# RMS norm factors taken on all partitions: one product of ones instead of column sums and a spread

### Which function is being tuned?

```python
def rmsnorm(x, w):
    xf = x.astype(jnp.float32)
    y = xf * lax.rsqrt(jnp.mean(xf * xf, axis=-1, keepdims=True) + EPS)
    return (y * w.astype(jnp.float32)).astype(x.dtype)

...
    x = x + jnp.concatenate([o_a, o_b], axis=-1) @ w_out
    h = rmsnorm(x, norm2_w)
    u = causal_dwconv(h @ w_up, ffn_conv_w)
    gate, up = u[..., :D_FF], u[..., D_FF:]
    x = x + (jax.nn.silu(gate) * up) @ w_down
...
    return rmsnorm(x, final_norm_w)
...
    h = rms_norm(x, norm1_g[l])
...
    x = x + jnp.einsum('bsc,cd->bsd', mix, w_out[l])
    h = rms_norm(x, norm2_g[l])
```

### Which lines change?

For the eight norms `cols` becomes one product of a tile of ones by the partial sums of 512 tokens, so that every partition holds all 512 sums. VectorE scales them and adds EPS while reading PSUM, ScalarE takes the root of 512 columns in place, and VectorE takes the reciprocal in four pieces of 128 columns (`diag`). The stage `spread`, with its four products and ScalarE's copy, is gone, and with it one "|" of the chain. The figures of the stage model follow: `cols` 0.15 to 0.7 and `diag` 0.8 to four times 0.82. Group means, variances of the convolution's norm and the output's norms stay as they were.

```diff
-VECTOR_US = {"prep": 1.28, "high": 0, "unit": 0.45, "cdiag": 0.8, "diag": 0.8, "cols": 0.15, "cvar": 0.15, "mean": 0.15, "var": 0.15,
+VECTOR_US = {"prep": 1.28, "high": 0, "unit": 0.45, "cdiag": 0.8, "diag": 0.82, "cols": 0.7, "cvar": 0.15, "mean": 0.15, "var": 0.15,
...
     def factor(self, r):
 
         late = ["|"] if r in (F_A + 1, F_B + 1) else []
-        return ["|"] + late + [("cols", r), "|", ("diag", r), "|"] + late + [("spread", r)]
+        return ["|"] + late + [("cols", r), "|"] + [("diag", r, i) for i in range(4)]
...
                 elif name == "cols":
                     act.wait_ge(s["q_v"], count("q_v", *stage))
-                    A(small[:, 16:20], small[:, 8:12], ACT.Sqrt).then_inc(s["q_sd"], 1)
-                elif name == "spread":
-                    r = a_
-                    act.wait_ge(s["q_spread"], count("q_spread", *stage))
...
-                    A(rinv[:], PS[:, bank_of[stage][0], :], ACT.Copy).then_inc(s["q_R"], 1)
...
+                    A(rinv[:], rinv[:], ACT.Sqrt).then_inc(s["q_sd"], 1)
...
                 elif name == "cols":
                     dve.wait_ge(s["q_cols"], count("q_cols", *stage))
-                    root_in(small[:, 8:12], bank, 1.0 / D, "q_v")
+                    r = a_
+                    if r in (F_A + 1, F_B + 1):
+                        dve.wait_ge(s["x_done"], count("x_done", "fx", r - 1, KT - 1))
+                    elif r:
+                        dve.wait_ge(s["h_x"], count("h_x", "ax", r - 1, KT - 1))
+                    TS(rinv[:], PS[:, bank, :], 1.0 / D, EPS, ALU.mult, ALU.add).then_inc(s["q_v"], 1)
                 elif name == "diag":
                     dve.wait_ge(s["q_sd"], count("q_sd", "cols", a_))
-                    V_.reciprocal(small[:, 24:28], small[:, 16:20]).then_inc(s["q_diag"], 1)
+                    part = rinv[:, stage[2] * 128:stage[2] * 128 + 128]
+                    V_.reciprocal(part, part).then_inc(s["q_R"], 1)
                 elif name == "ax":
                     r, k = stage[1:]
-                    dve.wait_ge(s["q_R"], count("q_R", "spread", r))
+                    dve.wait_ge(s["q_R"], count("q_R", "diag", r, 3))
...
                 elif name == "cols":
                     pe.wait_ge(s["q_acc"], count("q_acc", "acc", a_, KT - 1))
-                    token_sums(sums(a_), stage, "q_cols")
-                elif name == "spread":
-                    pe.wait_ge(s["q_diag"], count("q_diag", "diag", a_))
-                    along_tokens(small[:, 24:28], stage, "q_spread")
+                    over_partitions(sums(a_), stage, "q_cols")
```

More of the change, by code:

```diff
@@ L67 @@
     "silu": ("f_silu",), "fin": ("a_f", "a_hi"), "low": ("a_lo",), "ffn2": ("r_relu",), "fin2": ("a_hi",),
-    "sq": ("q_sq",), "acc": ("q_acc",), "cols": ("q_cols", "q_v", "q_sd"), "diag": ("q_diag",),
-    "spread": ("q_spread", "q_R"), "ax": ("h_x", "h_hi"), "al": ("h_lo",), "fx": ("x_done",), "v": ("v_gelu",),
+    "sq": ("q_sq",), "acc": ("q_acc",), "cols": ("q_cols", "q_v", "q_sd"), "diag": ("q_R",),
+    "ax": ("h_x", "h_hi"), "al": ("h_lo",), "fx": ("x_done",), "v": ("v_gelu",),
     "turn": ("v_turned", "v_copied"), "mean": ("v_neg",), "dev": ("v_ssq",), "var": ("q_v", "q_sd"),
@@ L77 @@
 FREES = {"out": "x_done", "group": "x_done", "gate": "u_evac", "up": "u_evac", "v": "v_gelu", "u": "u_gelu", "sig": "g_sig",
-         "val": "g_ready", "ffn2": "r_relu", "cols": "q_v", "spread": "q_R", "turn": "v_copied", "mix": "m_b",
+         "val": "g_ready", "ffn2": "r_relu", "cols": "q_v", "turn": "v_copied", "mix": "m_b",
          "cmean": "c_cen", "cvar": "q_v", "cnorm": "c_n", "fcols": "q_v", "fturn": "fin_evac", "gturn": "gate_set",
          "gbias": "gate_set"}
-VECTOR_US = {"prep": 1.28, "high": 0, "unit": 0.45, "cdiag": 0.8, "diag": 0.8, "cols": 0.15, "cvar": 0.15, "mean": 0.15, "var": 0.15,
+VECTOR_US = {"prep": 1.28, "high": 0, "unit": 0.45, "cdiag": 0.8, "diag": 0.82, "cols": 0.7, "cvar": 0.15, "mean": 0.15, "var": 0.15,
              "inv": 0.15, "fcols": 0.15, "finv": 0.15, "fturn": 1.25, "spread": 0, "sq": 0, "turn": 0, "dev": 0, "sig": 0,
@@ L111, in put @@
         self.vector_us += VECTOR_US.get(name, PASS_US)
-        if name in ("cols", "spread", "turn", "mix", "cmean", "cvar", "cnorm", "fcols", "gturn", "gbias"):
+        if name in ("cols", "turn", "mix", "cmean", "cvar", "cnorm", "fcols", "gturn", "gbias"):
             n = len(self.shared)
@@ L1140, in _ @@
             taps_done, inner = 0, 0
-            last_spread = 0
+            last_sum = 0
             for stage in dense.order:
@@ L1177, in _ @@
                     act.wait_ge(s["x_done"], x_ready(r, k))
-                    if k == 0 and last_spread:
-                        act.wait_ge(s["q_spread"], last_spread)
+                    if k == 0 and last_sum:
+                        act.wait_ge(s["q_cols"], last_sum)
                     if k == 0 and r == N_A2:
@@ L1191, in _ @@
                     act.wait_ge(s["q_v"], count("q_v", *stage))
-                    A(small[:, 16:20], small[:, 8:12], ACT.Sqrt).then_inc(s["q_sd"], 1)
-                elif name == "spread":
-                    r = a_
-                    act.wait_ge(s["q_spread"], count("q_spread", *stage))
[L1197 to L1200, removed]
-                    A(rinv[:], PS[:, bank_of[stage][0], :], ACT.Copy).then_inc(s["q_R"], 1)
-                    if r not in (N_A, N_A2):
-                        last_spread = count("q_spread", *stage)
+                    A(rinv[:], rinv[:], ACT.Sqrt).then_inc(s["q_sd"], 1)
+                    if a_ not in (N_A, N_A2):
+                        last_sum = count("q_cols", *stage)
                 elif name == "ax":
```

### What does the profiler show before the change?

How to read it: one execution, slowest core, us unless ns; L and a number is a source line. 1 busy time by engine, 2 the same in 40 slices (tenths; PEclk the granted TensorE clock), 3 DMA queues, 4 the chain that set the end, 5 groups by cost and what they waited for, 6 DMA issues and landing times.

```text
span 2530.8 us, 35213 instructions
## 1 busy us (share of the span) xinstructions
PE 2468.8 (98%) x13946; PEld 2030.2 (80%) x13946; DVE 1510.8 (60%) x2468; ACT 1096.2 (43%) x1772; POOL 57.5 (2%) x114
## 2 busy tenths in 40 slices
PE   6999999999999999999999999999999999999997
PEld 5888877787788888888888788787887888888886
DVE  4224546666366766656669844575888646655555
ACT  4123237777545444446444443444443424333332
POOL 0000000000000011000000000000000000000000
PEclk9999999999999999999999999999999999999998
DMA  5322330110345555565435454423223332333331
GB/s 197 100 92 90 122 116 20 60 60 19 116 126 169 198 197 189 196 208 183 138 96 184 153 187 135 152 82 97 86 81 97 104 100 83 117 105 95 100 100 58
DMA packets 318502, 304.36 MB, mean 120 GB/s; under 512 B 10255, under 2 KB 277892, under 8 KB 318212
## 3 DMA queue, kind: packets, MB, share of 16 engines
q1 hardware_dynamic: 302276, 239.73, 32.1%
q0 software_dynamic: 14976, 58.20, 5.6%
q10 hardware_dynamic: 1088, 4.19, 0.4%
HBM read 244.41 MB, written 57.67 MB: 119 GB/s over the span
## 4 chain that ended last, share of the span: by engine, by line
PE 89%; DVE 5%; ACT 2%; issue 2%; DMA 1%; DVEq 0%; POOLq 0%; POOL 0%; ACTq 0%; SPq 0%
PE PS L2067 15%; PE PS L2069 14%; PE PS L2068 14%; PE PS L1744 11%; PE PS L2084 7%; PE PS L2085 7%; PE PS L2086 7%; PE PS L1892 3%; PE PS L2026 1%; PE PS L1878 1%; PE PS L2002 1%; PE PS L2014 1%; DVE cg L1694 1%; DVE x L1591 1%; PE PS L1807 1%
## 5 line engine op out<-in xcount | busy, mean ns | idle before, releaser
L2067 PE MATMUL PS<-hh,wh 128*128 128x512 f32 x1728 | 677.8, 392 | 2.6 <-DVE hl L1564 1.8
L2069 PE MATMUL PS<-hh,wl 128*128 128x512 f32 x1728 | 673.4, 390 | 0.0
L2068 PE MATMUL PS<-hl,wh 128*128 128x512 f32 x1728 | 673.1, 390 | 0.0
L943 ACT ACTIVATE wh<-raw 128x1024 fp32r<-128x1024 f32 x352 | 366.6, 1055 | 486.3 <-PE PS L2086 344.7
L1295 DVE TENSOR_TENSOR wl<-raw,wh 128x1024 fp32r<-128x1024 f32 x286 | 346.2, 1222 | 277.4 <-ACT wh L943 277.2
L1591 DVE TENSOR_TENSOR x<-x,PS 128x512 f32<-128x512 f32 x432 | 293.1, 684 | 174.2 <-PE PS L2086 173.1
L2067 PEld LDWEIGHTS PS<-hh,wh 128*128 128x128 f32 x1728 | 324.9, 188 | 72.1 <-DVE hl L1564 3.6
L2069 PEld LDWEIGHTS PS<-hh,wl 128*128 128x128 f32 x1728 | 324.7, 188 | 68.2
L2068 PEld LDWEIGHTS PS<-hl,wh 128*128 128x128 f32 x1728 | 324.9, 188 | 66.8 <-issue 0.5
L2084 PE MATMUL PS<-fh,wh 128*128 128x512 f32 x864 | 343.0, 397 | 10.3 <-DVE x L1591 8.5
L2085 PE MATMUL PS<-fl,wh 128*128 128x512 f32 x864 | 337.6, 391 | 0.0
(11 more groups left out here) (293 smaller groups left out, 2550.6 us busy)
## 6 DMA issues: line engine op xcount, KB each, us to landing
raw<-in_w_ff SPq DMA_DIRECT2D x128, 512.0 KB, 4.1
raw<-in_w_up SPq DMA_DIRECT2D x88, 512.0 KB, 4.3
wl_s<-wl POOLq DMA_DIRECT2D x66, 512.0 KB, 5.4
wl<-wl_s SPq DMA_DIRECT2D x66, 512.0 KB, 3.5
raw<-in_w_in SPq DMA_DIRECT2D x60, 512.0 KB, 3.9
raw<-in_w_down SPq DMA_DIRECT2D x44, 512.0 KB, 5.6
raw<-in_w_out SPq DMA_DIRECT2D x32, 512.0 KB, 3.9
qkvz_s<-st POOLq DMA_DIRECT2D x16, 512.0 KB, 2.9
```

Source lines behind the costliest of these rows:

```text
L943: A(whs(slot), raw[:, k % 2], ACT.Copy).then_inc(s["w_hi"], 1)
L2067: mm(bank, wh[:, k % 4, cut], hh[:, kk, span(a_)], start=kk == 0, stop=False)
L2068: mm(bank, wh[:, k % 4, cut], hl[:, kk, span(a_)], start=False, stop=False)
L2069: last = mm(bank, wl[:, k % 4, cut], hh[:, kk, span(a_)], start=False, stop=kk == KT - 1)
```

### How long did it take before?

| what | value |
|---|---|
| median of 3 runs | 2531.78 us (2530.27 to 2531.98) |
| the profiled execution's own time | 2532.64 us |
| its span in the profile | 2530.8 us |
| mean granted clock of TensorE | 0.993 of full |
| busy: PE | 2468.8 us (98%) |
| busy: PE weight load | 2030.2 us (80%) |
| busy: DVE | 1510.8 us (60%) |
| busy: ACT | 1096.2 us (43%) |
| chain that ended last | PE 89%, DVE 5%, ACT 2% |

### Faster or slower?

New time over old: 1.0015, so close to no change.

The changed kernel took 2534.51 us (median of 20 runs, 2531.91 to 2537.76) against 2531.01 us for the kernel before on the same chip (20 runs, 2529.68 to 2533.24). The ratio is 1.0015 with a 95% interval of 1.0009 to 1.0021: 3.5 us slower, where 4.4 us faster were forecast. The profiled execution took 2533.29 us.

What follows compares the result with a forecast made beforehand. Behind the mixers the kernel was taken as bound by TensorE, busy 98% of the span. 7.4 us saved on TensorE less 3 us charged for VectorE gave 4.4 us faster: 2527 us, range 2522.5 to 2531.

Steps and rivals of the forecast that it cites:

- TensorE's saving: In each of eight norms, one product of 0.86 us replaces steps of 0.90 and 0.89 us: about 7.4 us saved.
- The price of the reciprocals: On VectorE, 0.95 us per 128-column piece, 3.8 us a norm; some 34 us in all with the wider PSUM read.
- What was charged for it: VectorE's extra work mostly falls into idle time; 2 us charged at the 1668 us norm, 1 before block two's feed-forward.
- The strongest way to the other side: VectorE's extra 3.8 us become TensorE waits in three or four norms: 11 to 15 us lost, about 2537 us; slower 0.10.

### Why the time went up instead of down

**The main cause.** The reciprocal of 512 columns on VectorE, 3.4 us in a norm, holds up the emptying of TensorE's banks, and TensorE waits. With the reciprocals cut to 4 columns and everything else of the changed kernel in its place, the time fell from 2534.5 to 2521.9 us, 12.6 us, and TensorE's recorded waits from 25.1 to 14.8 us. That is more than the 9.2 us that the change gains without the long reciprocals (2531.1 to 2521.9). The other way round, four such reciprocals added to each norm of the kernel before, with nothing else changed, cost 16.4 us. Part of these losses seems to come through TensorE's clock: the mean granted clock was 0.9944 in the 20 runs of the changed kernel and 0.9954 in the five with short reciprocals, which by estimate is some 2.5 of the 12.6 us. With short reciprocals the kernel also works on other numbers; whether these alone move the clock was not tried.

**TensorE's saving: right.** The prediction took 7.4 us for one product of ones in place of the column sums and the spread. The trace of the changed kernel gives the same (0.86 us for the new product, 0.93 saved in each of eight norms), and with short reciprocals, in the old order of the stages, the kernel took 2521.9 us against 2531.1 for the one before: 9.2 us, of which some 0.8 may be the clock and about 1 stays open.

**The price of the reciprocals: right.** It was taken from two small reciprocals (552 ns for 64 columns, 353 for 32) as 0.95 us for a piece of 128 and 3.8 us for a norm. Measured were 917 ns on average and 3.4 us for four in a row; with the wider read of PSUM VectorE had 29.3 us more to do, 34 were forecast. The Trainium skill's page "VectorE: DVE Perf Modes", section "First, the fixed hardware budget", says that the reciprocal runs as an iterative divide in hardware, with a repeat count of 8. The trace is in keeping with it: 6.2 ns a column between the two small reciprocals, where a plain scale and add of 512 columns out of PSUM takes 684 ns in all, 1.3 ns a column. The page states no time for it.

**What was charged for it: the step that failed.** The prediction held that most of VectorE's extra work "falls into idle time", and charged 3 us: 2 for one norm at the end of block one and 1 for one ahead of block two's feed-forward. Neither was worked out from rows (the three banks of 1.36 us that it names are 4.1 us, more than the delay of 3 us that it forecast), and the other norms were put at nothing. Measured were 12.6 us. VectorE's idle time (40% of the span before) is scarcer where the reciprocals fall: six of the eight norms are followed by a down projection, and in these six VectorE was busy for 62.9 of 76.0 us (83%) in the kernel before. TensorE fills a bank there every 1.36 us, and VectorE, with a pass of the norm after each bank, empties one every 1.26 us (at 1671.82, 1673.08 and 1674.34 us in the changed kernel). It makes up 0.1 us a bank, so a delay of 3.4 us stays until the three banks are full and TensorE waits. The waits near these six norms grew from 9.6 to 17.7 us in all; with short reciprocals they were 7.6. The two norms in the first output projection, with a bank only every 5.4 us, had no wait in any of these three kernels. So the charge was near at the place that the prediction looked at, where the waits grew by 2.8 us (1.1 to 3.9) against 2 charged. It was too small for the other five, where the waits with full reciprocals are 1.3 to 1.7 us longer in each than with short ones, against 1 us charged for all five.

**A wait costs more than its record.** Each cost about 0.3 us more, since the product before it does not overlap the next and the product behind it takes 0.34 instead of 0.23 us to the next. With 8 more waits that is 2.4 us. The recorded waits grew by 8.4 us, and 8.4 + 2.4 less the 7.4 saved is 3.4 us, near the measured 3.5.

**The order of the stages: not foreseen.** The changed kernel with its full work, but with every other stage where the kernel before had it, took 2531.0 us (ratio 0.9998, 0.9989 to 1.0007), the changed kernel 2534.5 (1.0015, 1.0009 to 1.0021). So about 3.5 us of the 12.6 come only with the new order, and 9.1 are the reciprocals' price in the old one; with short reciprocals the two orders took the same 2521.9 us. Which edit makes the 3.5 was not tried: the model's new figures, the boundary that is gone, or the four reciprocals being stages of their own.

**The strongest way to the other side came near, in part by luck.** The prediction named a loss of 11 to 15 us against 7.4 won, and about 2537 us, if the 3.8 us turned up undiminished as waits in three or four norms. The loss was 12.6 us, but it turned up in six norms, diminished to 1.3 to 2.4 us of recorded wait in each; the rest is what waits cost beyond their record, and the clock.

### What carries over to other kernels?

Where TensorE writes through a few banks, work moved to the engine that empties them is priced at the stages that follow it: how often a bank fills there, and how often that engine comes to empty one with its other passes in between. That engine's mean share of busy time does not tell it. A short step on the bottleneck engine can be cheaper than a long one elsewhere: here two steps of 0.9 us on TensorE kept the reciprocal at 4 columns. To see which it is, cut the moved work to a few columns in place and time that, before the schedule is touched.

### What did the runs show of the hardware?

A reciprocal of 32 columns in float32 took 353 ns on VectorE, one of 64 columns 552 ns and one of 128 columns 894 to 953 ns: about 6.2 ns for each further column where a reciprocal stands alone; four of 128 in a row took 3.39 us.

The granted clock fell to its lower level, 1.2 of 2.4 GHz, for a stretch of about 3 us after some waits and not after others. The kernel before lost it at a wait of 2.72 us that ended at 1722 us, where its products then followed each other every 0.43 instead of 0.23 us:

```profile
1722.19 0.79 PE L2084 MATMUL PS<-fh,wh 128*128 128x512 f32 x1 [2.72 <-DVE x L1591]
1722.79 0.63 PE L2085 MATMUL PS<-fl,wh 128*128 128x512 f32 x1
1723.21 0.63 PE L2086 MATMUL PS<-fh,wl 128*128 128x512 f32 x1
```

The changed kernel, whose delay at that place was split into shorter waits (0.65 and 1.09 us, then 2.11 and 1.07), kept the full clock there. The length of the waits does not settle it: the kernel before also lost the clock at 1445 us, behind waits of 0.15 and 0.88 us, and the changed kernel kept it behind waits of 0.15 and 0.86 us at the same place.
